# Segment sums and exponentials later in the round, and one product moved from GpSimd to VectorE

## What was changed

TensorE's first half of the segment sums moves from the round's beginning to behind z, its second half to behind the product inside the chunk. ScalarE's two exponentials move behind the gating of z. VectorE's masking of the decays and its forming of the next segment input move to the round's end. The product xdd of x with its decay goes from GpSimd to VectorE, behind the taps of the first unit.

```diff
@@ -335,7 +335,7 @@
 
         self.d_wm = ring("d_wm", NWM)
         self.v_rhi, self.p_seg, self.a_exp = sem("v_rhi"), sem("p_seg"), sem("a_exp")
-        self.p_cb, self.v_cbm, self.v_xd, self.l_xdd, self.v_mb = sem("p_cb"), sem("v_cbm"), sem("v_xd"), sem("l_xdd"), sem("v_mb")
+        self.p_cb, self.v_cbm, self.v_xd, self.v_xdd, self.v_mb = sem("p_cb"), sem("v_cbm"), sem("v_xd"), sem("v_xdd"), sem("v_mb")
         self.p_z, self.a_zs, self.p_y1, self.p_y2 = sem("p_z"), sem("a_zs"), sem("p_y1"), sem("p_y2")
         self.v_y2, self.v_y1, self.v_gated = sem("v_y2"), sem("v_y1"), sem("v_gated")
         self.a_ss2, self.l_rs2, self.a_yn = sem("a_ss2"), sem("l_rs2"), sem("a_yn")
@@ -774,15 +774,6 @@
             e.wait_ge(s.a_hTb, c)
         e.tensor_tensor(out=heads(b.hT[:]), in0=heads(b.hT[:]), in1=per_head(c, 1), op=ALU.mult).then_inc(s.l_hT, 1)
 
-    def decay_x(c):
-        if c == 0:
-            e.wait_ge(s.v_da, 3)
-        else:
-            e.wait_ge(s.p_st, 2 * c)
-        e.tensor_tensor(out=heads(b.xdd[:]), in0=heads(b.x_tok[:, c, :]),
-                        in1=b.dtd[:, c * 16:(c + 1) * 16].unsqueeze(2).to_broadcast([128, 16, 64]),
-                        op=ALU.mult).then_inc(s.l_xdd, 1)
-
     def norm_tail(c):
         e.wait_ge(s.a_ss2, 2 * c + 2)
         if c >= 1:
@@ -806,8 +797,6 @@
         t = r - 1
         if 1 <= t < NCH:
             decay_state(t)
-        if 0 <= t < NCH:
-            decay_x(t)
         if 0 <= t < NCH:
             norm_tail(t)
         for j in LOADS[r]:
@@ -1070,7 +1059,7 @@
 
     def to_state(c, g):
         bank = place("st", 2 * c + g)
-        e.wait_ge(s.l_xdd, c + 1)
+        e.wait_ge(s.v_xdd, c + 1)
         e.matmul(bank[:], lhsT=b.B_tok[:, c, g * 128:(g + 1) * 128], rhs=b.xdd[:, g * 512:(g + 1) * 512],
                  start=True, stop=True).then_inc(s.p_st, 1)
 
@@ -1086,24 +1075,25 @@
         ks = UNITS[r]
         if f < NCH:
             scores(f)
-            segments(f, 0)
         gate_c(ks[0])
         h_part(ks[0])
         short_samples(ks[0])
-        if f < NCH:
-            segments(f, 1)
         if 0 <= p:
             to_features(p)
         if 0 <= t < NCH:
             z_part(t)
             if t == NCH - 1:
                 z_samples()
-            if t >= 1:
-                from_state(t)
+        if f < NCH:
+            segments(f, 0)
+        if 1 <= t < NCH:
+            from_state(t)
         if ks[0] >= 1:
             gate_b(ks[0] - 1)
         if 0 <= t < NCH:
             inside_chunk(t)
+        if f < NCH:
+            segments(f, 1)
         if len(ks) >= 2:
             gate_c(ks[1])
         if 0 <= t < NCH:
@@ -1462,11 +1452,7 @@
     for r in range(NCH + 2):
         f, t, p = r, r - 1, r - 2
         ks = UNITS[r]
-        if f < NCH:
-            decays(f, 0)
         gate_c(ks[0])
-        if f < NCH:
-            decays(f, 1)
         first_tap(ks[0])
         if 0 <= p:
             to_features(p)
@@ -1474,6 +1460,10 @@
             z_gate(t)
             if t == NCH - 1:
                 z_samples()
+        if f < NCH:
+            decays(f, 0)
+        if f < NCH:
+            decays(f, 1)
         if len(ks) >= 2:
             gate_c(ks[1])
         if 0 <= t < NCH:
@@ -1733,6 +1723,14 @@
         mul(b.xdt[:].rearrange("p (h q) -> p h q", h=16), b.x_tok[:, c, :].rearrange("p (h q) -> p h q", h=16),
             bc3(b.dt_tok[:, c, :], 16, 64), s.v_xd)
 
+    def x_times_decay(c):
+        if c == 0:
+            e.wait_ge(s.v_da, 3)
+        else:
+            e.wait_ge(s.p_st, 2 * c)
+        mul(b.xdd[:].rearrange("p (h q) -> p h q", h=16), b.x_tok[:, c, :].rearrange("p (h q) -> p h q", h=16),
+            bc3(b.dtd[:, c * 16:(c + 1) * 16], 16, 64), s.v_xdd)
+
     def weights_in_chunk(c):
         e.wait_ge(s.a_exp, 2 * c + 2)
         e.wait_ge(s.v_cbm, c + 1)
@@ -1808,11 +1806,9 @@
         if 0 <= t < NCH:
             x_times_dt(t)
         gate_h(ks[0])
-        if f < NCH:
-            weights_in_chunk(f)
         taps(ks[0])
-        if f + 1 < NCH:
-            decay_input(f + 1)
+        if 0 <= t < NCH:
+            x_times_decay(t)
         if 1 <= t < NCH:
             from_state(t)
         if ks[0] >= 1:
@@ -1824,9 +1820,13 @@
             gate_h(ks[1])
         if 0 <= t < NCH:
             state_sum(t, 1)
+        if f + 1 < NCH:
+            decay_input(f + 1)
         if len(ks) >= 2:
             gate_b(ks[1] - 1)
             taps(ks[1])
+        if f < NCH:
+            weights_in_chunk(f)
         for k in ks[2:]:
             gate_h(k)
             gate_b(k - 1)
```

## What the kernel has to compute

```python
def ssd_scan(x, dt, a, b_in, c_in, h0):
    ...
    xd = (x * dt[..., None]).reshape(bsz, nc, q, g, r, p)
    a_cum = jnp.cumsum(da, axis=2)
    seg = a_cum[:, :, :, None] - a_cum[:, :, None, :]
    decay = jnp.exp(jnp.where(mask[:, :, None, None], seg, -jnp.inf))
    cb = jnp.einsum('bclgn,bcsgn->bclsg', cc, bc)
    y_diag = jnp.einsum('bclsg,bclsgr,bcsgrp->bclgrp', cb, decay, xd)
    decay_s = jnp.exp(a_cum[:, :, -1:] - a_cum)
    states = jnp.einsum('bcsgn,bcsgr,bcsgrp->bcgrpn', bc, decay_s, xd)
    ...
y = y + ssd_d.astype(jnp.float32)[:, None] * xs
y = y.reshape(bsz, l, D_SSD) * jax.nn.silu(z.astype(jnp.float32))
yg = yg * lax.rsqrt(jnp.mean(yg * yg, axis=-1, keepdims=True) + EPS)
sc, new_sc_conv = causal_dwconv(g_c * h, st_sc_conv, sc_conv_w)
y_sc = g_b * sc
```

## Where the time went without the edit

| what | value |
|---|---|
| median of 3 runs | 1206.86 us |
| the profiled execution's own time | 1204.8 us |
| its span, slowest core | 1203.5 us |
| TensorE busy | 1050.5 us (87%) |
| VectorE busy | 738.9 us (61%) |
| ScalarE busy | 572.9 us (48%) |
| GpSimd busy | 248.3 us (21%) |
| first and last product into Y start | 199.5 and 511.6 us, 16 chunks |
| granted TensorE clock, 300 to 350 us | 0.99 |
| granted TensorE clock, 400 to 450 us | 0.91 |

### Its profile

One profiled execution on the slowest core, in us unless ns is written; L12 is line 12 of the kernel. 1 busy time (PEld: TensorE's weight loads), 2 busy tenths in 40 slices (PEclk: granted clock), 3 DMA queues, 4 the chain that ended last, 5 costly groups with the idle time before them and its releaser, 6 DMA issues.

```text
span 1203.5 us, 18978 instructions; the slowest of 8 cores (1190.1 to 1203.5 us)
## 1 busy us (share of the span) xinstructions
PE 1050.5 (87%) x6210; PEld 503.3 (42%) x6210; DVE 738.9 (61%) x864; ACT 572.9 (48%) x990; POOL 248.3 (21%) x308
## 2 busy tenths in 40 slices
PE   3589949696979797975799959999999999999997
PEld 2245524343434343432344424444444444444443
DVE  3669987686868677642799726556565656422232
ACT  4648855556565656434122326555555555221111
POOL 3420101223232423200556310111111111000000
PEclk9789979898999989987899979999999999999999
DMA  8644300001101101075699641333333333233331
GB/s 230 137 63 71 55 3 14 14 1 28 18 10 27 18 10 28 1 149 181 229 311 314 201 107 28 57 64 63 56 53 54 53 53 54 88 112 106 105 105 57
DMA packets 38118, 100.14 MB, mean 83 GB/s; under 512 B 5863, under 2 KB 7895, under 8 KB 37735
## 3 DMA queue, kind: packets, MB, share of 16 engines
q1 hardware_dynamic: 22327, 67.96, 17.8%
q0 software_dynamic: 15696, 30.97, 15.7%
HBM read 103.40 MB, written 26.92 MB: 108 GB/s over the span
## 4 chain that ended last, share of the span: by engine, by line
PE 72%; ACT 7%; DVE 7%; issue 6%; DMA 5%; POOL 1%; SPq 1%; ACTq 0%; DVEq 0%; POOLq 0%
PE Fa L878 3%; PE Fb L878 3%; PE Fe L878 3%; PE Fd L878 3%; PE Fh L878 3%; PE Fc L878 3%; PE Ff L878 3%; PE Fg L878 3%; PE Rd L878 3%; PE Rb L878 3%; PE Ra L878 2%; PE Rc L878 2%; PE Fg L1252 2%; PE Fb L1252 2%; PE p4ba L1169 2%
## 5 line engine op out<-in xcount | busy, mean ns | idle before, releaser
L1627 DVE SCALAR_TENSOR_TENSOR p5acca<-p5rawa,c_cwf,p5acca 128x512 f32<-128x512 f32 x60 | 45.1, 752 | 54.5 <-ACT p5acca L1275 51.4
L1627 DVE SCALAR_TENSOR_TENSOR p5accc<-p5rawc,c_cwf,p5accc 128x512 f32<-128x512 f32 x58 | 43.6, 751 | 42.1 <-ACT p5accc L1275 39.1
L1627 DVE SCALAR_TENSOR_TENSOR p5accb<-p5rawb,c_cwf,p5accb 128x512 f32<-128x512 f32 x58 | 43.6, 751 | 41.9 <-ACT p5accb L1275 38.6
L1275 ACT ACT_TABLE_LOAD x37 | 47.5, 1283 | 17.6 <-DMA p1xa<-xp 5.1
L1028 PE MATMUL SG<-Rhi,lst_b 128*128 128x512 bf16 x64 | 21.5, 421 | 34.4 <-ACT Mbb L1275 19.4
L720 POOL TENSOR_SCALAR rs<-ss 128x2 f32<-128x2 f32 (+1 forms) x17 | 6.8, 398 | 211.8 <-ACT yn L1275 211.7
L782 POOL TENSOR_TENSOR xdd<-x_tok,dtd 128x1024 bf16<-128x1024 bf16 x16 | 39.6, 2478 | 48.0 <-SPq L375 48.0
L1275 ACT ACTIVATE p6ja<-p6ya 128x1024 bf16<-128x1024 f32 (+1 forms) x9 | 9.5, 1056 | 72.2 <-DVE p6ya L1624 72.2
L1275 ACT ACTIVATE p6jb<-p6yb 128x1024 bf16<-128x1024 f32 x8 | 8.5, 1057 | 66.9 <-DVE p6yb L1624 66.9
L775 POOL TENSOR_TENSOR hT<-hT,dec_all 128x1024 f32<-128x1024 f32 x15 | 30.3, 2023 | 28.1 <-ACT hTb L1275 28.1
L1275 ACT ACTIVATE yn<-t 128x512 bf16<-128x512 f32 x32 | 19.9, 622 | 33.4 <-DVE t L1621 33.4
(11 more groups left out here) (775 smaller groups left out, 2760.3 us busy)
## 6 DMA issues: line engine op xcount, KB each, us to landing
wd<-w_down_t POOLq DMA_DIRECT2D x22, 256.0 KB, 5.4
ssm_s<-oba SPq DMA_DIRECT2D x8, 512.0 KB, 6.1
ssm_s<-obb SPq DMA_DIRECT2D x8, 512.0 KB, 5.7
y_p<-p6oa SPq DMA_DIRECT2D x8, 512.0 KB, 2.9
y_p<-p6ob SPq DMA_DIRECT2D x8, 512.0 KB, 2.9
p4xa<-xp SPq DMA_DIRECT2D x6, 512.0 KB, 6.3
x_d<-p4ya SPq DMA_DIRECT2D x6, 512.0 KB, 4.1
p6xa<-x_d SPq DMA_DIRECT2D x6, 512.0 KB, 4.5
```

The source lines that it names most:

```text
L1275: e.activation(out=out, in_=in_, func=func, **kw).then_inc(sem, 1)
L1627: e.scalar_tensor_tensor(out=out, in0=in0, scalar=scalar, in1=in1, op0=ALU.mult, op1=op1).then_inc(sem, 1)
```

## A guess before measuring

TensorE carries most of the mixer loop but waits once per round; winning 5 us in each of five or six rounds and perhaps 0.5 us in the others gives about 30 of 1206.9 us: 1177 us, range 1158 to 1199.

## On the chip

New time over old: 0.9959, so close to no change.

The changed kernel took 1202.61 us (median of 8 runs) against 1206.78 us for the kernel before; the ratio of their times is 0.9959, with a 95% interval of 0.994 to 0.9977. The gain is clear of the noise but small, 4 to 5 us, about a seventh of the 30 us that were forecast.

The account below looks back on a forecast made before the run.

Parts of the forecast that it names:

- TensorE stands still for the exponential: Mixer loop: once per round TensorE waits for ScalarE's first exponential to empty a PSUM pair; 34.4 us over the loop, removed.
- a wait for the normed rows: Long-wait rounds: TensorE next needs the transposed normed rows, so some 2.3 us of the 5.8 us idle remain.
- a round with the long wait: Five or six loop rounds: 3.5 us of wait, 1.6 us of clock and two exponentials fewer in the chain make 5 us each.
- the clock's part: First z product behind the long idle: 3.46 us against 1.89 for the next, so 1.6 us in clock to win back.
- the other rounds: Loop rounds without the long wait: perhaps 0.5 us won in each.
- nearly neutral: Moving xdd to VectorE: about 2.07 us added 16 times, 39.6 us off GpSimd; VectorE has slack, GpSimd mostly waits.
- the slow side: VectorE work added ahead of the state product delays the gated output, ending near 1215 us; slower by over 0.2%: chance 0.08.

## Afterwards

### Why the prediction was right about the wait and wrong about the size

The forecast was 30 us, 1177 us in a range of 1158 to 1199; the gain was 0.41% (1202.61 us). The direction was right, the size was not, and the time lies outside the range.

The main cause of the measured outcome is a trade inside the loop. A step is the time from one chunk's product into Y to the next; it holds one or two units of the short convolution. With the exponentials behind z, the five one-unit steps fell by 20.2 us together; they stayed at 17.8 us each, for 21.6 before, when the product xdd was put back on GpSimd, so it is the new order that won them. At the round's end the same order put VectorE's mask product (the decays times the masked scores), beside GpSimd's decay of the state, ahead of what TensorE and ScalarE wait for, and the ten two-unit steps grew by 10.3 us; the start of the loop grew by 4.5. TensorE's idle time in the loop came out the same, 53.5 us for 53.9; the net gain is busy time, 274.7 us for 279.7 with the same matmuls, at a granted clock of 0.96 for 0.93.

- That TensorE stands still for the exponential, and that the change takes this away: right. Waits for the exponentials' PSUM pair fell from 33.1 us to 5.6. (The 34.4 us that the prediction gives are all idle time of these matmuls. It says once per round; it was 12 rounds, five of them with 5.2 to 6.1 us, the others with less than 1.)
- That some 2.3 us would remain as a wait for the normed rows, and that a round with the long wait would win 5 us, clock included: nearly right. The wait was 2.3 to 2.9 us, and the five steps in question fell by 4.0 us each, from 21.6 to 17.5. Of the clock's part less came than was counted on: the first z product behind the wait ran in 1.89 us in two of the five, and in the other three in 3.0 to 3.4, for 3.1 to 3.6 before.
- That the other rounds would win 0.5 us each: wrong, and the step that failed. They lost 1.0 us each, 10.3 us in ten. The forecast followed ScalarE and TensorE through the new order and did not follow VectorE through the round's end. There the mask product and the next segment input now stand ahead of the masked scores, whose PSUM bank TensorE wants next, and ahead of the first gate product, for which ScalarE waits ahead of z's gating. What costs the time is that GpSimd's decay of the state meets VectorE there: the mask product takes 2.92 us for 1.22 in seven of the ten rounds, and in three the taps just ahead of it take 3.2 for 1.6. With the state's decay held back until the product xdt was done, and nothing else changed, the ten steps took 19.7 us for 21.3, and the loop from its first to its last Y 284.7 us for 301.1. With the mask product put behind the gate product instead, they took 19.6. With the next segment input alone taken from the round's end, they took 21.1: it was not the length of VectorE's queue but the product that GpSimd stretches.
- That the move of xdd from GpSimd to VectorE is "nearly neutral", at about 2.07 us of VectorE a round, and that it could lead to the slow side: wrong, in the change's favour. xdd took 1.22 us once GpSimd was out of the way, and the state part's sum behind it still waited for Y (0.24 us, 14 times). With xdd put back on GpSimd the profiled span was 1214.8 us for 1198.1. The new order alone was slower than the kernel before, by a ratio of 1.0119 (1.0005 to 1.0233), and the move of xdd made a gain of it. The prediction counted only what GpSimd's traffic does to the length of one product, and not which of VectorE's products GpSimd would meet.
- A term was missing from the sum: round 0 has no z to hide the exponentials behind. The first Y came 4.5 us later; with the old order in round 0 alone it came 5.1 us earlier again, and the span fell by 5.2 us.

The sum of the profiled spans, then: 20.2 us won in one-unit steps, 10.3 lost in the others, 4.5 lost at the start, and none elsewhere, which is the 5.4 us measured. With the mask product later the loop took 280.5 us from first to last Y, 30.5 less than before, and the median span of cores 0 to 3 was 1171.2 us for 1197.6: a gain near the forecast's size was there to be had, but not by the order that the change gives VectorE.

How the two engines meet can be read from the traces. In six of the kernels, the one before among them, 65 of VectorE's bf16 products with both inputs in SBUF began while GpSimd's decay of the state or its xdd ran. They began 0.06 to 1.85 us ahead of GpSimd's end, and all ended 1.07 to 1.15 us behind it, as products do that wait for the other's end and then run nearly their whole 1.22 us. In the one-unit round shown, where VectorE's product came first, it took its 1.22 us, and GpSimd's small product rs of the norm was the one stretched, to 1.49 us for 0.69. The Trainium skill, "SBUF — State Buffer", section "SBUF: two separate sides", says that VectorE and GpSimd share one pair of SBUF ports as an exclusive lock, taken also by a VectorE instruction with two SBUF inputs against a GpSimd one that reads SBUF, and held for the whole instruction. The traces agree, by the ends named above. The section "Who interferes with whom" of that page of the Trainium skill adds that the order of issue decides which one blocks. The two cases above agree: 2.92 us for 1.22 where GpSimd came first, 1.49 for 0.69 where VectorE did.

One thing is left open: why steps in mid-loop stop at 19.3 and 19.4 us in the two better kernels. Their waits for z's gating (up to 1.5 us) point to ScalarE's chain of tap, transposed rows, table load and gating, but nothing was run to tell.

### What to carry to other kernels

When work moves behind a later stage, walk every engine's queue through the new place, not just the queues of the wait that is removed: what now stands in front of the small product that frees a bank or that another engine waits for? Put such small releasing products ahead of long ones. Mark when GpSimd's long products run, and keep VectorE's two-input SBUF products that others wait for out of that time; holding GpSimd back by one wait won 16.3 us in this loop. And price the first pass through a loop apart: a wait hidden behind a stage that the first round lacks shows in full.

### What the runs showed of the hardware

An idle stretch of 5.77 us was followed by a stage with a granted clock of 0.84; one of 2.85 us left the clock at 1.00 in the step read, though in other rounds of the same kernel the z product behind a wait of 2.88 or 2.87 us took 3.22 or 3.39 us, not 1.89. A VectorE product of 128x2048 bf16 took 1.22 us alone and 2.92 us with GpSimd's product of 128x1024 f32 begun 0.5 us ahead of it; whenever such a product began beside a long one of GpSimd's, it ended 1.07 to 1.15 us behind that one's end (65 times in six kernels). GpSimd's product of 128x2 elements took 0.69 us alone and 1.49 us beside such a VectorE product. The masked scores (0.42 us) and the gate products (0.69 us), which read one operand from PSUM, had the same length in every kernel, to 0.02 us. Moving 1.2 us of work per round from VectorE to GpSimd, which took 2.5 us for it, made the profiled span 16.7 us longer.
